# Other places for the chain's hops, the values' taps and the block solve in a gated-DeltaNet layer on eight cores

## The chip, the cores and the metric

The kernel runs on the 8 cores of one Trainium2 chip, as one program in which every core works on its own 64 of the 512 tokens. The metric is the device time of the slowest core in microseconds, median of several runs. Before the change it is 545.26 us (3 runs, 545.1 to 547.27).

A core has five engines that work side by side and are tied together by semaphores: TensorE (PE) for matmuls, VectorE (DVE), ScalarE (ACT), GpSimd (POOL), and SyncE (SP), which here only issues DMAs.

## The reference, cut to what matters

One layer: a gated DeltaNet mixer and a SwiGLU feed-forward block, each behind an RMSNorm. D_MODEL is 1024; there are 8 query/key heads and 16 value heads of 128 columns.

```python
proj = h @ w_in
qkv  = silu(causal_depthwise_conv(proj[..., :4096], conv_w))   # 4 taps along the tokens
z    = proj[..., 4096:6144]
q, k = l2norm(q), l2norm(k);  beta = sigmoid(b);  g = -exp(a_log) * softplus(a + dt_bias)
# chunked delta rule: inside a chunk a unit lower triangular system is solved,
# between chunks the state goes on
sol  = triangular_solve(L + eye, [v_beta, k_beta * exp(gc)])
def step(S, chunk):
    v_new = u_i - w_i @ S
    o = (q_i * exp(g_i)) @ S + attn_i @ v_new
    S = S * exp(g_last) + k_dec.T @ v_new
o = o * rsqrt(mean(o*o) + eps) * norm_w * silu(z)
x = x + o @ w_out
x = x + (silu(h @ w_gate) * (h @ w_up)) @ w_down;   out = rmsnorm(x, final_norm_w)
```

## The kernel before, in words

**Groups.** The 16 value heads are worked off as 8 groups g of 2 heads a that share one key head. Each core projects keys and values of all 512 tokens for a group (three tiles of 128 columns x 512 tokens: k, v0, v1) and queries, z and everything behind the state for its own 64 tokens. The tokens are cut in 4 chunks t of 128.

**A group on TensorE** (`delta_rule`, L961 on). The inverse of each chunk's triangular matrix is built in levels: blocks of 16 x 16 are solved on VectorE, and three levels of matmuls join them to 128. Level i of head a is one of eight "halves" n = 2i + a. In half n TensorE does the fill items of step `half n`, waits for the masked product `pmat` of VectorE, multiplies with it (L987, called P below, and L994, called Y), and then comes step `mid n` with its own fill. A fill item is a set of three matmuls of 128 x 512 (L746) that belongs to the projection of a coming group; in group 7, where nothing is left to project, it is a part of the output projection (L796). The table `FILL` sets one item in each `half` and each `mid`. A tile of 8 items ends in `mid3`, `mid7` and in the windows behind half 7; from group 2 on all tiles go through one PSUM bank, so the item in `half4` also waits until VectorE has taken the tile that ended in `mid3` out of it (L1515). The weights of the fill (`whi`, `wlo`) are cut in a high and a low part by GpSimd (L702, L704).

**The chain.** The state of group g - 1 goes from chunk to chunk while group g is worked on. Each chunk is a chain of hops that change engine: z (PE L920, copied to `zbuf` by ACT L1332), s (PE L927, then `state` by DVE, L1740 for chunk 0, L1742 behind it), k (PE L899, for the last chunk also L903, then `rbuf` by DVE L1729 and `attn` L1735), z again. The table `HOP_AT` names the step behind whose work a hop is issued on TensorE; VectorE goes by the same table. Every engine works in the order in which its instructions are written, so a hop that waits holds up all that is behind it.

**VectorE in half n** (`beside_level`): `pmat` L1797 first, then hops, tile evacuations, and then beside the level: own decay (half 0 and 1), one tap of the values' convolution in each of halves 1 to 3 (L1561 into `va`, after a first tap that ScalarE does with L1276), parts of the block solve of the next group in halves 3, 4 and 5 (products L1619 and sums L1624 over 64 x 64 and 64 x 512), a tap of the keys of group g + 2 in halves 5 to 7 (L1561 into `kf`, after a first one by ACT L1285).

**GpSimd** masks the decay rows of group g + 2 (L532, L535) between the splits of the weights; it waits there for a DMA (`dcmat`). Late in a group it makes `kdec` (L686).

**SyncE's queue** in group g, in order: the round trip of the unsolved blocks of g + 1 through HBM (L562, L567), the decay rows of g + 2 (L556), weights (L547), the round trip of the solved blocks of g + 1 (L573, wait, L576 into `packed`), weights. In front of group 0 the same stands for groups 0 and 1, between loads of 2 MB tiles; behind them come four tiles of 2 MB for the output projection (L625).

## Time and profile before

| | |
|---|---|
| median of 3 runs | 545.26 us |
| the profiled execution | 543.32 us, its span 541.5 us on core 6 (cores 528.9 to 541.5) |
| granted TensorE clock | 0.926 on core 6, 0.926 to 0.939 over the cores |
| TensorE busy, share of the span | 441.8 us, 82% |
| VectorE | 304.5 us, 56% |
| ScalarE | 240.7 us, 44% |
| GpSimd | 146.3 us, 27% |
| chain that ended last | PE 49%, DVE 29%, DMA 8%, issue 6%, ACT 5% |

Busy time is the time in which an engine executes; matmuls of TensorE are pipelined, so a busy TensorE can still be slow. The clock is a share of full speed: 1.00 is 2.4 GHz and 0.50 is 1.2 GHz. The chain is followed back from the last instruction, at each step to whatever released it. The span divides in about 143 us until group 1 begins (projections of q and z, group 0), groups 1 to 7 until 451 us, the close of group 7, the output projection and the feed-forward block.

### The profile page before, as it was taken

How to read it: one execution, taken by the hardware profiler on the slowest of the kernel's cores; microseconds unless marked ns; L12 is line 12 of the kernel's file. 1: busy time of each engine (PE TensorE's matmuls, PEld its weight loads, DVE VectorE, ACT ScalarE, POOL GpSimd, SP SyncE). 2: the span in 40 equal slices, each digit the busy share in tenths (PEclk: the TensorE clock that was granted, in tenths of full speed). 3: DMA queues.
4: the chain of work that ended last, by engine and by line, in shares of the span. 5: the costliest groups of instructions: out<-in, count | busy, mean ns of one | idle time of the engine just before them, and what ended most of it. 6: DMA issues, size and time to landing. Idle time of an engine off the chain costs nothing.

```text
span 541.5 us, 7005 instructions; the slowest of 8 cores (528.9 to 541.5 us)
## 1 busy us (share of the span) xinstructions
PE 441.8 (82%) x2439; PEld 319.4 (59%) x2439; DVE 304.5 (56%) x680; ACT 240.7 (44%) x603; POOL 146.3 (27%) x141
## 2 busy tenths in 40 slices
PE   1999539877868967885996788869698789899996
PEld 1757226656757856774885667658587456433332
DVE  2974357492688559658865965785685525200000
ACT  3536051557335644664574447446527434112111
POOL 2731050364054306415430641462401010000000
PEclk9999959979887997999799889889989789999999
DMA  8946566695330131122014112111103956989991
GB/s 203 350 159 228 187 219 234 183 337 218 96 101 10 40 122 40 50 78 82 10 41 121 40 48 80 44 47 41 45 1 87 364 201 191 347 318 345 341 367 51
DMA packets 30194, 82.17 MB, mean 152 GB/s; under 512 B 19344, under 2 KB 20304, under 8 KB 26704
## 3 DMA queue, kind: packets, MB, share of 16 engines
q1 hardware_dynamic: 30160, 81.73, 45.7%
q8 instruction: 20, 0.33, 0.2%
q14 instruction: 14, 0.11, 0.1%
HBM read 76.70 MB, written 5.01 MB: 151 GB/s over the span
## 4 chain that ended last, share of the span: by engine, by line
PE 49%; DVE 29%; DMA 8%; issue 6%; ACT 5%; SPq 1%; POOL 1%; DVEq 0%; ACTq 0%; POOLq 0%
PE bank L746 12%; PE bank L1133 7%; DVE blk_t L1619 6%; DVE va L1561 5%; PE bank L1154 4%; PE bank L994 3%; PE bank L899 3%; PE bank L781 3%; PE bank L796 3%; DVE amat L1594 3%; DVE pmat L1797 3%; DMA dcmat<-decay_rows 2%; PE bank L1019 2%; DMA solved<-blk_x 2%; PE bank L987 2%
## 5 line engine op out<-in xcount | busy, mean ns | idle before, releaser
L1359 ACT CAST yr<-bank 128x256 fp32r<-128x256 f32 (+1 forms) x128 | 55.1, 483 | 139.4 <-PE bank L994 139.3
L746 PE MATMUL bank<-h_hi,wlo 128*128 128x512 f32 x192 | 93.3, 486 | 26.4 <-DVE raw L1515 12.8
L746 PE MATMUL bank<-h_hi,whi 128*128 128x512 f32 x192 | 80.5, 419 | 0.0
L746 PE MATMUL bank<-h_lo,whi 128*128 128x512 f32 x192 | 80.3, 418 | 0.0
L1561 DVE SCALAR_TENSOR_TENSOR va<-raw,cols,va 128x512 f32<-128x512 f32 x48 | 44.2, 947 | 46.2 <-ACT va L1276 46.2
L702 POOL CAST whi<-wraw 128x512 fp32r<-128x512 f32 x47 | 37.9, 806 | 117.6 <-PE bank L746 94.5
L704 POOL TENSOR_TENSOR wlo<-wraw,whi 128x512 fp32r<-128x512 f32 x47 | 65.1, 1384 | 3.8
L746 PEld LDWEIGHTS bank<-h_hi,wlo 128*128 128x128 f32 x192 | 40.1, 209 | 39.2 <-DVE raw L1515 17.6
L899 PE MATMUL bank<-state,kf 128*128 128x256 f32 x42 | 18.3, 526 | 41.8 <-DVE state L1742 24.1
L994 PE MATMUL bank<-yr,pmat 128*128 128x256 f32 (+1 forms) x256 | 45.8, 306 | 1.7 <-DVE pmat L1797 1.7
L746 PEld LDWEIGHTS bank<-h_hi,whi 128*128 128x128 f32 x192 | 39.1, 204 | 9.4
L994 PEld LDWEIGHTS bank<-yr,pmat 128*128 128x128 f32 x256 | 40.1, 215 | 5.1 <-DVE pmat L1797 2.1
L746 PEld LDWEIGHTS bank<-h_lo,whi 128*128 128x128 f32 x192 | 40.1, 209 | 4.7 <-issue 0.2
L987 PEld LDWEIGHTS bank<-pmat,yr 128*128 128x128 f32 x192 | 32.8, 218 | 14.0 <-issue 6.3
L532 POOL COPY qhat<-dcmat 128x128 f32<-128x128 f32 x7 | 3.3, 475 | 128.0 <-DMA dcmat<-decay_rows 128.0
L899 PEld LDWEIGHTS bank<-state,kf 128*128 128x128 f32 x42 | 7.7, 229 | 50.2 <-DVE state L1742 29.8
L987 PE MATMUL bank<-pmat,yr 128*128 128x128 f32 x192 | 31.5, 292 | 2.3 <-DVE pmat L1797 1.8
L1797 DVE TENSOR_TENSOR pmat<-bank,cst 128x512 fp32r<-128x512 f32 x48 | 32.6, 678 | 1.3 <-PE bank L994 0.9
L686 POOL TENSOR_TENSOR kdec<-ktok,cd 128x512 f32<-128x512 f32 x16 | 18.1, 1152 | 50.4 <-PE bank L927 50.4
L1133 PE MATMUL bank<-big,h 128*64 128x512 f32 x64 | 28.3, 595 | 0.0
L1729 DVE SCALAR_TENSOR_TENSOR rbuf<-bank,gates,vn 128x128 f32<-128x128 f32 x48 | 14.6, 346 | 22.8 <-PE bank L899 10.4
L1889 DVE TENSOR_TENSOR acts<-bank,sg 128x256 f32<-128x256 f32 (+1 forms) x6 | 2.4, 402 | 44.5 <-ACT sg L1446 44.5
(221 smaller groups left out, 849.9 us busy)
## 6 DMA issues: line engine op xcount, KB each, us to landing
big<-in_wide_tiles SPq DMA_DIRECT2D x6, 2048.0 KB, 14.6
wraw<-in_kv_tiles SPq DMA_DIRECT2D x23, 512.0 KB, 3.7
late<-in_ffn_tiles SPq DMA_DIRECT2D x5, 2048.0 KB, 15.7
big<-in_out_tiles SPq DMA_DIRECT2D x4, 2048.0 KB, 21.0
big<-in_ffn_tiles SPq DMA_DIRECT2D x4, 2048.0 KB, 11.3
dcmat<-decay_rows SPq DMA_DIRECT2D x8, 512.0 KB, 4.0
unsolved<-amat SPq DMA_DIRECT2D x8, 512.0 KB, 4.1
last<-in_ffn_tiles SPq DMA_DIRECT2D x2, 2048.0 KB, 13.4
```

The source lines that it names most:

```text
L702: nc.gpsimd.tensor_copy(whi[slot][:, :, :], wraw[n % RAW_RING][:, ks, :]).then_inc(hi_ready, 1)
L704: nc.gpsimd.tensor_tensor(wlo[n % RAW_RING][:, ks, :], wraw[n % RAW_RING][:, ks, :], whi[slot][:, :, :].bitcast(F32), ALU.subtract).then_i ...
L746: mm = nc.tensor.matmul(bank[stream_bank(st)][:, :], w, r[:, k, :], start=(k == 0 and j == 0), stop=(k == KD - 1 and j == 2))
L899: mm = nc.tensor.matmul(chain_in, kf[g % KF_RING][:, t, :], state[:, :, :].rearrange("p a i -> p (a i)"), start=True, stop=True)
L987: mm = nc.tensor.matmul(b4[a][:, t, :], yr[:, a, t, 1, :], pmat[:, a, t, :], start=True, stop=True)
L994: mm = nc.tensor.matmul(dst, pmat[:, a, t, :], src, start=True, stop=True)
L1133: mm = nc.tensor.matmul(bank[c % 3][j * OWN:(j + 1) * OWN, 0:width], h2[:, k % HALF, k // HALF, :], slot[:, k, cols], start=(n == 0), stop ...
L1154: mm = nc.tensor.matmul(bank[Y_BANK][hf * OWN:(hf + 1) * OWN, :], acts[:, k0 + k, :], by_rows(slot)[:, k, hf * COLS:(hf + 1) * COLS], star ...
L1359: op = nc.scalar.copy(yr[:, a, 2 * hf:2 * hf + 2, 0:parts, :], pair[:, :, 0:parts, :])
L1561: nc.vector.scalar_tensor_tensor(out=acc, in0=src, scalar=cw[:, g, 1 + tile, j:j + 1], in1=acc, op0=ALU.mult, op1=ALU.add).then_inc(done i ...
L1619: nc.vector.tensor_tensor(tmp, wide(first), wide(second), ALU.mult).then_inc(solve_step, 1)
L1797: nc.vector.tensor_tensor(pmat[:, a, :, :], b4[a][:, :, :], over_tiles(LEVEL0 + i - 1), ALU.mult).then_inc(pm_done, 1)
```

## The change

Four edits:

1. **Hops.** z goes from `half n` to `mid n` (n = 0, 2, 4, 6), behind the fill of `mid n`. k goes from `mid1`, `mid3`, `mid5` to a new step `start2`, `start4`, `start6`: on TensorE behind the fill of `half n` and ahead of the wait for `pmat`; on VectorE behind the evacuation and ahead of what stands beside the level. s and o stay.
2. **Taps of the values.** The first taps leave ScalarE (L1276, an ACTIVATE) for VectorE (a TENSOR_SCALAR in half 0), and the other three go from halves 1, 2, 3 to 0, 1, 2.
3. **Block solve.** Its last product and sum (64 x 512) become a fourth part, in half 6 in place of half 5.
4. **Prologue.** The round trips and rows for groups 0 and 1 are issued on ScalarE's queue, not SyncE's. ScalarE's instructions change order: `silu_k(1)` comes ahead of `decay(1)`, and `decay(1)` and the q evacuations come behind the solved round trip of group 0. The gates z are copied and get their Silu in one instruction over 128 x 1024 in group 0, half 6 (a new semaphore `sz_done`). VectorE evacuates the tile (0, 2) ahead of the first solve.

```diff
-HOP_AT = {("z", 0): "half0", ("s", 0): "half1", ("k", 1): "mid1", ("z", 1): "half2", ("s", 1): "half3", ("k", 2): "mid3",
-          ("z", 2): "half4", ("s", 2): "half5", ("k", 3): "mid5", ("z", 3): "half6", ("o", 3): "half7"}
+HOP_AT = {("z", 0): "mid0", ("s", 0): "half1", ("k", 1): "start2", ("z", 1): "mid2", ("s", 1): "half3", ("k", 2): "start4",
+          ("z", 2): "mid4", ("s", 2): "half5", ("k", 3): "start6", ("z", 3): "mid6", ("o", 3): "half7"}
-V_TAPS = (1, 2, 3)
+V_TAPS = (0, 1, 2)
-SOLVE_PARTS = (3, 4, 5)
+SOLVE_PARTS = (3, 4, 5, 6)
...
@@ SyncE, ahead of group 0
-            load_blocks(0)
-            load_rows(1)
             sp.wait_ge(big_used, 1)
             load_wide(0, 4)
             load_kv_tile(5)
-            load_solved(0)
...
@@ TensorE
                     fill(f"half{n}")
+                    chain_at_step(f"start{n}")
                     pe.wait_ge(pm_done, g * HALVES + n + 1)
...
@@ ScalarE, ahead of group 0
                 take_a(0, a)
+            load_blocks(act, 0)
+            load_rows(act, 1)
+            act.preload_act_table_set(SILU_SET)
+            silu_k(1)
+            act.preload_act_table_set(NLE_SET)
+            evac_q(1)
+            take_keys(1)
+            evac_z(0)
+            load_solved(act, 0)
+            for c in range(2):
+                evac_qt(c)
             for a in range(2):
                 for first in range(0, NT, DECAY_TILES):
                     decay(1, a, first)
-            act.preload_act_table_set(SILU_SET)
-            silu_k(1)
-            evac_q(1)
-            take_keys(1)
-            evac_z(0)
-            for c in range(2):
-                evac_qt(c)
             for n in range(1, NZ):
                 evac_z(n)
-            act.preload_act_table_set(NLE_SET)
...
-                    if n < 2:
-                        first_taps_v(g, n)
...
                     if g == 0 and since == 1:
+                        nc.scalar.activation(sz[:, :, :], sz[:, :, :], ACT.Silu).then_inc(sz_done, 1)
...
@@ VectorE
+            def first_taps_v(g, a):
+                evacuated(dve, STREAM.index(("kv", (g, 1 + a))))
+                if g > 0:
+                    dve.wait_ge(vt_done, g * 2 - 1 + a)
+                nc.vector.tensor_scalar(va[:, a, :], raw[:, 1 + a, PADC:PADC + T], cw[:, g, 2 + a, PADC:CONV], None, ALU.mult).then_inc(v_first, 1)
...
-            for part in range(3):
+            evac_kv(0, 2)
+            for part in range(4):
                 solve(0, part)
-            evac_kv(0, 2)
...
+                    if n == 0:
+                        for a in range(2):
+                            first_taps_v(g, a)
...
-                        chain_at_step(f"mid{n - 1}")
                     evac_with(f"half{n}")
+                    chain_at_step(f"start{n}")
                     beside_level(n)
```

TensorE's queue in group 4, from the hop s of half 3 on (`h_hi`, `h_lo` are the split activations, `wlo2` and `whi1` the weights of the tile that begins with the item of `half4`, `kf3` the keys of group 3). Before:

```order
L927 MATMUL bank7<-zbuf_126,kdec_105 128x128 x2
L746 MATMUL bank6<-h_hi_82,wlo1_88 128x512
L746 MATMUL bank6<-h_lo_83,whi0_90 128x512
L746 MATMUL bank6<-h_hi_82,whi0_90 128x512
L899 MATMUL bank7<-state_127,kf3_110 128x256
L746 MATMUL bank6<-h_hi_82,wlo2_89 128x512
L746 MATMUL bank6<-h_lo_83,whi1_91 128x512
L746 MATMUL bank6<-h_hi_82,whi1_91 128x512
```

After:

```order
L924 MATMUL bank7<-zbuf_126,kdec_105 128x128 x2
L743 MATMUL bank6<-h_hi_82,wlo1_88 128x512
L743 MATMUL bank6<-h_lo_83,whi0_90 128x512
L743 MATMUL bank6<-h_hi_82,whi0_90 128x512
L743 MATMUL bank6<-h_hi_82,wlo2_89 128x512
L743 MATMUL bank6<-h_lo_83,whi1_91 128x512
L743 MATMUL bank6<-h_hi_82,whi1_91 128x512
L896 MATMUL bank7<-state_127,kf3_110 128x256
```

The hop k of chunk 2 stood between the items of `mid3` and `half4`; it now stands behind both.

VectorE's queue in group 4, from the second part of the solve to the hop k of chunk 3 (`blk_a`, `blk_x`, `blk_t`, `blk_u` belong to the block solve of group 5, `kf2` to the keys of group 6). Before:

```order
L1797 TENSOR_TENSOR pmat_101<-bank1,cst_49 128x512
L1619 TENSOR_TENSOR blk_t_121<-blk_a_119,blk_x_120 64x512
L1624 TENSOR_REDUCE blk_u_122<-blk_t_121 64x64
L1619 TENSOR_TENSOR blk_t_121<-blk_x_120,blk_u_122 64x512
L1624 TENSOR_REDUCE blk_x_120<-blk_t_121 64x8x8
L1561 SCALAR_TENSOR_TENSOR kf2_109<-raw_93,cols_52,kf2_109 128x512
L1797 TENSOR_TENSOR pmat_101<-bank0,cst_49 128x512
L1742 SCALAR_TENSOR_TENSOR state_127<-state_127,gates_54,bank7 128x128 x2
L1729 SCALAR_TENSOR_TENSOR rbuf_125<-bank7,gates_54,vn_75 128x128 x2
L1735 SCALAR_TENSOR_TENSOR attn_124<-bank7,cc_72,dg0_112 128x64 x2
```

After:

```order
L1801 TENSOR_TENSOR pmat_101<-bank1,cst_49 128x512
L1619 TENSOR_TENSOR blk_t_121<-blk_a_119,blk_x_120 64x512
L1624 TENSOR_REDUCE blk_u_122<-blk_t_121 64x64
L1554 SCALAR_TENSOR_TENSOR kf2_109<-raw_93,cols_52,kf2_109 128x512
L1801 TENSOR_TENSOR pmat_101<-bank0,cst_49 128x512
L1743 SCALAR_TENSOR_TENSOR state_127<-state_127,gates_54,bank7 128x128 x2
L1730 SCALAR_TENSOR_TENSOR rbuf_125<-bank7,gates_54,vn_75 128x128 x2
L1736 SCALAR_TENSOR_TENSOR attn_124<-bank7,cc_72,dg0_112 128x64 x2
L1619 TENSOR_TENSOR blk_t_121<-blk_x_120,blk_u_122 64x512
L1624 TENSOR_REDUCE blk_x_120<-blk_t_121 64x8x8
```

The last product and sum of the solve have gone from half 5 to behind the chain's `rbuf` and `attn` in half 6.

## Rows read from the trace of the kernel before

**Rows 1.** Waits, whole kernel: engine line waited for, total us, times, longest.

```profile
POOL qhat L532 <- DMA dcmat<-decay_rows: 128.0, 7, 26.4
...
DVE va L1561 <- ACT va L1276: 46.2, 16, 7.9
...
PE bank L899 <- DVE state L1742: 24.1, 13, 3.5
```

**Rows 2.** Windows, groups 1 to 5, group 4, group 7: us, busy (instructions) by engine, clock, DMA.

```profile
142.92:384.40 241.48, 195.55 (x1126) 165.72 (x1126) 171.50 (x367) 128.34 (x335) 92.50 (x87) 0.92 0.20 60
287.24:335.88 48.64, 38.77 (x226) 33.01 (x226) 34.06 (x74) 25.72 (x67) 18.09 (x17) 0.93 0.20 60
420.85:450.73 29.88, 25.36 (x129) 15.59 (x129) 11.74 (x26) 11.89 (x27) 2.04 (x2) 0.83 0.68 252
```

**Rows 3.** Timeline of TensorE, group 4: start, us, instruction, [idle before].

```profile
304.81 1.22 PE L899 MATMUL bank<-state,kf 128*128 128x256 f32 x2 [3.15 <-DVE state L1742]
305.47 0.99 PE L746 MATMUL bank<-h_hi,wlo 128*128 128x512 f32 x1
...
307.11 0.95 PE L987 MATMUL bank<-pmat,yr 128*128 128x128 f32 x4
...
319.68 0.56 PE L994 MATMUL bank<-yr,pmat 128*128 128x128 f32 x4
```

**Rows 4.** Timeline of VectorE, group 4, and one first tap of the prologue.

```profile
38.52 0.47 DVE L1568 TENSOR_SCALAR kf<-raw,cols 128x512 f32<-128x512 f32 x1
...
291.17 0.75 DVE L1561 SCALAR_TENSOR_TENSOR va<-raw,cols,va 128x512 f32<-128x512 f32 x1 [3.52 <-ACT va L1276]
...
310.69 1.12 DVE L1619 TENSOR_TENSOR blk_t<-blk_x,blk_u 64x512 f32<-64x512 f32 x1
...
312.44 0.73 DVE L1561 SCALAR_TENSOR_TENSOR kf<-raw,cols,kf 128x512 f32<-128x512 f32 x1
...
315.36 0.61 DVE L1729 SCALAR_TENSOR_TENSOR rbuf<-bank,gates,vn 128x128 f32<-128x128 f32 x2 [1.07 <-PE bank L903]
...
316.27 1.27 DVE L1561 SCALAR_TENSOR_TENSOR kf<-raw,cols,kf 128x512 f32<-128x512 f32 x1
```

**Rows 5.** Timeline of GpSimd, group 4.

```profile
302.11 1.29 POOL L704 TENSOR_TENSOR wlo<-wraw,whi 128x512 fp32r<-128x512 f32 x1
...
314.96 2.04 POOL L686 TENSOR_TENSOR kdec<-ktok,cd 128x512 f32<-128x512 f32 x2
```

**Rows 6.** Timeline of ScalarE, group 4.

```profile
310.63 0.72 ACT L1285 ACTIVATE kf<-raw,cols 128x512 f32<-128x512 f32 x1
```

**Rows 7.** Timeline of SyncE's queue, group 4.

```profile
314.49 3.63 SPq L576 DMA_DIRECT2D packed<-solved  x8
```

**Rows 8.** Timeline of TensorE, group 7 and the first instruction behind it.

```profile
428.14 1.22 PE L899 MATMUL bank<-state,kf 128*128 128x256 f32 x2 [3.12 <-DVE state L1740]
...
431.20 1.12 PE L987 MATMUL bank<-pmat,yr 128*128 128x128 f32 x4
...
450.73 1.09 PE L1005 MATMUL bank<-cst,yr 128*128 128x128 f32 x8
```

**Rows 9.** Timeline of VectorE, group 7.

```profile
424.74 0.75 DVE L1561 SCALAR_TENSOR_TENSOR va<-raw,cols,va 128x512 f32<-128x512 f32 x1 [4.53 <-ACT va L1276]
```

**Rows 10.** Timeline of TensorE and VectorE, prologue and group 0.

```profile
77.06 1.12 PE L818 MATMUL bank<-cst,kf 128*128 128x128 f32 x4 [15.36 <-ACT kf L1241]
...
134.58 1.29 DVE L1684 TENSOR_TENSOR pmat<-packed,cst 128x512 fp32r<-128x512 f32 x2 [9.83 <-DMA packed<-solved]
```

**Rows 11.** Timeline of SyncE's queue, prologue and group 0.

```profile
53.67 0.33 SPq L562 DMA_DIRECT2D unsolved<-amat  x1
60.88 2.85 SPq L567 DMA_DIRECT2D blk_a<-unsolved  x8
...
98.63 0.34 SPq L556 DMA_DIRECT2D dcmat<-decay_rows  x1
...
129.61 3.64 SPq L576 DMA_DIRECT2D packed<-solved  x8
```

More of the change, by code:

```diff
@@ L429, in build @@
         qs_done = sem("qs_done")
+        sz_done = sem("sz_done")
         qsq_done = sem("qsq_done")
@@ L535, in mask_rows, with load_rows, load_blocks, load_solved @@
                 ops.tensor_tensor(dcmat[:, a, :, :], dcmat[:, a, :, :], over_tiles(UNSEEN), ALU.add).then_inc(arg_done, 1)
+        def load_rows(queue, g):
+            if g > 0:
+                queue.wait_ge(dg_done, 2 * g)
+            queue.dma_start(dcmat[:, :, :, :].rearrange("p a t i -> p (a t) i"),
+                         decay_rows[2 * NT * g:2 * NT * (g + 1), :].unsqueeze(0).to_broadcast([P, 2 * NT, P])).then_inc(rows_in, 16)
+        def load_blocks(queue, g):
+            queue.wait_ge(a_done, 2 * g + 2)
+            queue.dma_start(unsolved.rearrange("m x -> (m x)")[0:P * 2 * NT * P].rearrange("(p x) -> p x", p=P),
+                         amat[g % 2][:, :, :, :].rearrange("p a t i -> p (a t i)")).then_inc(unsolved_out, 16)
+            queue.wait_ge(unsolved_out, 16 * (g + 1))
+            blocks = unsolved[:, 0:BASE * 2 * NT * P].rearrange("m (r q i) -> m q r i", r=BASE, i=P)[:, :, :, 0:BASE]
+            for m in range(BLOCKS):
+                queue.dma_start(blk_a[m * 2 * NT:(m + 1) * 2 * NT, 0:BASE * BASE].rearrange("q (r i) -> q r i", i=BASE),
+                             blocks[m, :, :, :]).then_inc(blocks_in, 16)
+        def load_solved(queue, g):
+            queue.wait_ge(solve_step, SOLVE_STEPS * (g + 1))
+            queue.dma_start(solved, blk_x[:, 0:BASE * BASE]).then_inc(solved_out, 16)
+            queue.wait_ge(solved_out, 16 * (g + 1))
+            for m in range(BLOCKS):
+                queue.dma_start(packed[m * BASE:(m + 1) * BASE, :, :],
+                             solved[m * 2 * NT:(m + 1) * 2 * NT, :].rearrange("q (i j) -> i q j", j=BASE)).then_inc(packed_in, 16)
         block = ctx.enter_context(nc.Block())
@@ L600, in _ @@
             sp.wait_ge(rows_out, 16)
-            load_rows(0)
+            load_rows(sp, 0)
             sp.wait_ge(squares_in_bank, 1)
@@ L617, in _ @@
             for g in range(GROUPS - 1):
-                load_blocks(g + 1)
+                load_blocks(sp, g + 1)
                 if g + 2 < GROUPS:
-                    load_rows(g + 2)
+                    load_rows(sp, g + 2)
                 if g == 0:
@@ L634, in _ @@
                     if u == 0:
-                        load_solved(g + 1)
+                        load_solved(sp, g + 1)
             def load_ffn(i):
@@ L1361, in delta_rule @@
                     for kind, t in HOP_AT:
-                        if g > 0 and kind == "z" and HOP_AT[kind, t] == f"half{n}":
+                        if g > 0 and kind == "z" and HOP_AT[kind, t] == f"mid{n}":
                             hop(g - 1, kind, t)
-                    if n < 2:
-                        first_taps_v(g, n)
                     if n in DECAY_HALVES and g + 2 < GROUPS:
@@ L1663, in solve @@
                         summed(rows_of(blk_x, o + 4 * BASE, 4)[:, :, 0:4], tmps[s], True)
-                else:
+                elif part == 2:
                     after(13)
```

38 lines of the change are left out of this document (7 added, 31 removed).

## The prediction, on record before the changed kernel ran

> **What bounds the kernel now.** I read the chain that ended last first: TensorE 49% and VectorE 29% of it say that no single engine bounds the layer, but a relay between two. Then the windows by group [rows 2]: groups 1 to 5 take 241.48 us, 48.30 each, of which TensorE works 39.1; about 9 us a group is waiting. Group 7 takes 29.88 us at a granted clock of 0.83, though its work is small. Then the waits [rows 1]: VectorE waits 46.2 us in 16 pieces for ScalarE's first taps, 5.8 us a group; TensorE waits 24.1 us in 13 pieces in front of the hop k; GpSimd waits 128.0 us in 7 pieces for the decay rows, 18 us a group, and only then splits the weights. Last the timelines of group 4, which begins at 287.24. VectorE starts its first tap after 3.52 us of idleness [rows 4], and everything behind it is late by that; so the hop k of chunk 2 starts at 304.81 behind 3.15 us of idle TensorE, whose clock is then low: the fill item at 305.47 takes until 307.11, 1.64 us, about twice what a fill item takes at full clock [rows 3]. The last Y (half 7) starts at 319.68, 32.4 us into the group, and what follows it (windows, close of the group) is not touched by the change.
>
> All sums are against the profiled execution, 543.32 us (span 541.5, 1.8 around it); the median of the runs is 1.94 higher, and I add that at the end.
>
> **Groups 1 to 5: first part.** Taken from VectorE's path: the wait for ScalarE's taps, 5.8 us a group. Added: two TENSOR_SCALAR at 0.47 [rows 4], 0.94 us. VectorE would run some 4 us ahead, the hop k of chunk 1 would find its state ready, and ScalarE loses 2 x 0.74 us, which nobody waited for. But k of chunk 2 now stands behind one more fill item, that of `half4`. Its weights come from GpSimd, whose L704 ends at 302.11 + 1.29 = 303.40 [rows 5], and GpSimd's time hangs on the decay rows' DMA [rows 1], which is issued early in the group and does not move with the taps. I take 302.6 (302.2 to 303.4, as VectorE then stands less in GpSimd's way). The clock will be low after such an idle stretch, so the item takes 1.64 us: k of chunk 2 at 304.24, only 0.57 ahead of 304.81. P, which came behind k and the item (307.11), follows k directly after 0.66: 304.90, 2.2 us ahead.
>
> **Second part.** z of chunk 2 is now behind the fill of `mid4`, so ScalarE makes its copy later and its first tap of the keys (310.63 + 0.72 [rows 6]) hardly moves, and VectorE's tap at 312.44 becomes 311.4. With `pmat` and `state` (0.6 each) behind that tap, k of chunk 3 starts near 312.5; its `rbuf` starts 1.0 later, at 313.5, where the trace has 315.36. Then `rbuf` and `attn` 0.9, and now also the last product and sum of the solve, 310.69 to 312.44, 1.75 us [rows 4], the tap (0.73, or 1.27 beside GpSimd's work) and `pmat` 0.6. The product meets GpSimd's `kdec`, 2.04 us from 314.96 [rows 5]: the tap beside it took 1.27 us in place of 0.73. I count up to 1.02 (one of `kdec`'s two instructions) on top. So the last Y comes at 317.6 to 319.1; I take 318.4, 1.3 us ahead of 319.68, 31.16 us into the group. As this end hangs on the group's start by way of GpSimd, shorter groups gain less: the mean group is 48.30, group 4 is 48.64 [rows 2], so on average -0.94. TensorE will wait some 2.7 us ahead of that Y, and in about half of the groups find the low clock behind it; the three items and Y at half speed cost 1.5, so +0.75. **Groups 1 to 5: -0.2 each, -1.0 in all.** Bounds of a group: -2.5 (all of VectorE's 5.8 - 0.94 less the part of GpSimd) and +2.2.
>
> The Trainium skill ("SBUF — State Buffer", "SBUF: two separate sides") says that VectorE and GpSimd share a port pair as an exclusive lock, held for the whole instruction, which a VectorE operation with two SBUF inputs needs and a tensor_reduce does not. The trace agrees: 1.27 against 0.73 us for one tap [rows 4], beside `kdec` [rows 5]. By that rule the product that was moved can wait for one `kdec` instruction and its sum cannot.
>
> **The solved round trip.** The solve ends about 2.5 us later relative to the rest. `packed` is issued at 314.49 for 3.63 us [rows 7], 2.0 after the solve's end at 312.44. After the change: end at 316.5 to 317, issued until 322.5, landed near 324; spread_solved comes behind the windows. In group 0 VectorE starts it 1.33 us after the issue ends (129.61 + 3.64, 134.58 [rows 10, 11]). It stays hidden with about 1 us to spare; if the cover is gone it costs what is missing, 1 to 2 us a group.
>
> **Group 6: -0.2** (-1.2 to +0.4). No masks there, TensorE could run 4 us ahead, but the spread of `packed` bounds its end, and the solve ends no earlier.
>
> **Group 7.** Its work has no projection, no solve and no split, so what VectorE's wait of 4.53 us [rows 9] starts is not made good by anything: 3.12 us of idle TensorE at k of chunk 1 (428.14), then the low clock until near 437. P behind it starts at 431.20 [rows 8]. Without the wait VectorE has `state` by 425.2, k comes at 425.8, P at about 426.2: 5.0 ahead. The stretch that was slow (428 to 437, 8.7 us of work at half speed, 4.4 at full) gives 4 more if the clock stays high. Full-speed work of the group is 20 to 21 us; with the remaining waits at the hops (0.7 us each, and up to 1) I take 22.4 in place of 29.88: **-7.5** (-9.5 to -5; 0 if the clock falls anyway and the hops in `mid` make up for it).
>
> **Prologue and group 0.** TensorE idles 15.36 us before 77.06 for the keys of group 1, as ScalarE does `silu_k(1)` behind the masked rows; that wait goes, and TensorE has its keys some 8 us earlier. But the q evacuations and `decay(1)` now stand on ScalarE behind the wait for the solved round trip (near 81), and behind them the three z evacuations, so TensorE's z work and VectorE's q convolution come as before or up to 5 later. Group 1 begins when `packed` has landed, which is behind four tiles of 2 MB: issued 129.61, VectorE idle 9.83 [rows 10, 11]. The tiles are issued right behind the rows of group 2 (98.63), and those behind VectorE's own decay. **+0.5** (-2.5 to +3). Extra: one table load of 1.28 us, off the path.
>
> The solved and unsolved trips for group 0 leave SyncE's queue: issued 53.67, taken up 60.88 [rows 11], 7.2 us behind wide tiles. "DMA: Bandwidth & Descriptors", "Queues, rings and completion order", of the Trainium skill says that each issuing engine has its own row of rings and a DMA engine changes between rows by packets; by that the trip would take nearer 4 us, and the -2.5 end would be the likelier one.
>
> The close, output projection and feed-forward block are TensorE-bound, and their loads are issued as slots come free.
>
> **Sum:** +0.5 - 1.0 - 0.2 - 7.5 = -8.2, own execution 535.1, **median 537.1 us**.
>
> **Rivals.**
> (a) *The steady groups gain too.* If GpSimd's masks come early with the rest, or k of chunk 2 is not held by the item of `half4`, each group gains 2.5, the bound above: -8.2 - 5 x 2.3 = -19.7, **525.6**. For it: 5.8 us of waiting goes in each. Against: GpSimd's 128.0 us of waits for the DMA.
> (b) *Slower: k of chunk 2 behind the item.* The hop sits behind weights that GpSimd delivers late (303.40 or later), k at 305 or more; the solve's product in half 6 waits for `kdec`, the last Y comes after 321, at the low clock: +2.2 a group. Five groups give +11, with the rest +4.0: **549.3**. It turns the sign where a group loses over (7.5 + 0.2 - 0.5)/5 = 1.4 us. For it: only 0.57 us was gained at k; against: P is 2.2 ahead.
> (c) *The gain of group 7 is taken by loads.* DMA is busy at 0.68 in this window [rows 2]; if the feed-forward weights don't come earlier, the 7.5 is waited off: -0.7, **544.5**.
> (d) *ScalarE's queue holds the prologue.* While ScalarE waits for its round trips nothing behind moves; if z and q come 6 us late and push group 1: +6 in place of +0.5, **542.6**.
>
> **Numbers.** Forecast 0.52, (a) 0.20, (b) 0.10, (c) 0.08, (d) 0.10. A measurement of this kernel can tell about 0.5%, 2.7 us, from no change: faster means under 542.5. The forecast gives 0.48 of faster and 0.04 of same; (a) 0.20 faster; (d) half and half; (c) same 0.08; (b) slower. Faster 0.73, same 0.17, slower 0.10. The range 528 to 546 leaves out (b) and the far end of (a). The forecast's own range, from the terms' bounds, is 532 to 542.
>
> **What would show it.** Group 7's window near 22 us at a clock over 0.9, no idle in front of its first k. In groups 1 to 5 no wait of `va`, but TensorE idle some 1 to 2 us in front of the item of `half4` on GpSimd's `wlo`, and some 2 to 3 us in front of the last Y on `pmat`; lengths 48 +- 1. First k of the prologue before 70. It is wrong if TensorE waits for `packed` at a group's end, if L899 of chunk 2 starts later than 17.5 us into the group, or if group 1 begins after 146.

## The result, and the profile after

| | before | changed |
|---|---|---|
| median | 545.48 us (4 runs) | 560.89 us (4 runs, 557.15 to 564.34) |
| ratio of the changed kernel to before | | 1.0274, 95% interval 1.0199 to 1.035 |
| profiled execution | 543.32 us | 564.34 us |
| spans of the cores | 528.9 to 541.5 us | 528.9 to 562.6 us |
| granted clock of the slowest core | 0.926 | 0.883 |

The change made the kernel 2.7% slower, where 1.5% faster was forecast. One core is as fast as the fastest before, one is 34 us slower. In some executions of any kernel the cores of one die run at a lower granted clock and the time is some per cent longer; all ratios here leave these executions out, all medians have them in. The page of the slowest core, core 3:

```profile
span 562.6 us, 7006 instructions; the slowest of 8 cores (528.9 to 562.6 us)
## 1 busy us (share of the span) xinstructions
PE 455.8 (81%) x2439; PEld 329.9 (59%) x2439; DVE 295.1 (52%) x696; ACT 233.4 (41%) x588; POOL 132.1 (23%) x141
```

TensorE does the same 2439 matmuls in 455.8 us, against 441.8. VectorE has more instructions and less busy time. So the new time is not work: 14 us of it are the same matmuls at a lower clock, and the rest is waiting.

**Where it is.** The windows cut both executions at the same instruction, the transposes that follow the last Y of a group. The rows are: group 0's end to group 1's, then four groups, the step to group 6's end, the step to group 7's, and the rest. Columns as in [rows 2]. Before, core 6:

```profile
125.24:180.52 55.28, 43.31 (x257) 36.52 (x256) 34.49 (x75) 25.45 (x66) 19.39 (x19) 0.88 0.28 85
180.52:372.54 192.02, 155.14 (x902) 131.37 (x901) 136.95 (x293) 102.73 (x268) 73.17 (x69) 0.93 0.20 60
372.54:414.10 41.56, 35.96 (x221) 30.71 (x220) 26.29 (x68) 21.94 (x56) 9.61 (x9) 0.96 0.08 22
414.10:450.73 36.63, 31.31 (x175) 20.33 (x173) 16.67 (x35) 17.92 (x43) 2.04 (x2) 0.86 0.68 241
```

Changed, core 3:

```profile
128.42:192.13 63.71, 45.43 (x257) 37.43 (x256) 32.28 (x77) 24.41 (x63) 17.73 (x19) 0.79 0.32 96
192.13:397.59 205.46, 168.84 (x902) 140.79 (x901) 127.42 (x300) 99.12 (x260) 64.04 (x68) 0.85 0.18 56
397.59:436.59 39.00, 35.63 (x220) 30.36 (x219) 27.28 (x69) 21.09 (x54) 8.83 (x8) 0.96 0.06 18
436.59:471.62 35.03, 29.76 (x174) 20.33 (x172) 17.30 (x37) 17.10 (x41) 2.04 (x2) 0.90 0.74 250
```

The differences are +3.2 until group 0's last Y, +8.4, +13.4, -2.6, -1.6, and +0.2 for what is left: 21 us, the difference of the two executions. The +8.4 is only in part group 1: that group begins at 151.89, against 142.92 before [rows 2], so 5.8 of it stand ahead of group 1 and 2.6 in it. In the four steady groups the clock is 0.85 against 0.93, and the same 902 matmuls are busy for 13.7 us longer. That is the whole 13.4.

**Who waits now.** The waits of core 3 (total us, times, longest):

```profile
DVE rbuf L1730 <- PE bank L896: 37.0, 14, 5.9
...
DVE pmat L1685 <- DMA packed<-solved: 26.9, 7, 14.9
...
PE bank L743 <- POOL wlo L701: 21.6, 6, 5.2
...
PE bank L992 <- DVE pmat L1801: 13.7, 7, 2.3
```

The 46.2 us for ScalarE's taps [rows 1] are gone, and of TensorE's 24.1 for `state` 3.7 are left. In their place TensorE waits 21.6 us for GpSimd's weights, and VectorE 37.0 us (10.4 before) for the hop k that now stands behind those weights.

**One steady group.** TensorE in group 4 of the slowest core, which begins at 308.32:

```profile
314.63 0.59 PE L896 MATMUL bank<-state,kf 128*128 128x256 f32 x2
...
323.83 0.47 PE L743 MATMUL bank<-h_hi,wlo 128*128 128x512 f32 x1 [3.65 <-POOL wlo L701]
...
324.60 0.60 PE L896 MATMUL bank<-state,kf 128*128 128x256 f32 x2
324.85 0.93 PE L985 MATMUL bank<-pmat,yr 128*128 128x128 f32 x4
...
338.67 0.92 PE L992 MATMUL bank<-yr,pmat 128*128 128x128 f32 x4 [2.26 <-DVE pmat L1801]
```

and VectorE's wait for the hop k behind that item:

```profile
325.24 0.61 DVE L1730 SCALAR_TENSOR_TENSOR rbuf<-bank,gates,vn 128x128 f32<-128x128 f32 x2 [4.33 <-PE bank L896]
```

k of chunk 1 runs without a wait, P starts 16.5 us into the group (19.9 before [rows 3]) and the last Y at 30.35 (32.4 before). Up to there the change gains 2.1 us in this group, 1.0 in the mean of groups 2 to 5 of the two slowest cores. Then come the windows of the same two kernels, from the last Y to the transposes and from there to the next group. Before (group 4, core 6):

```profile
319.68:324.01 4.33, 3.55 (x22) 2.50 (x21) 2.24 (x3) 1.88 (x5) 2.06 (x2) 1.00 0.29 87
324.01:335.88 11.87, 10.17 (x73) 9.05 (x71) 8.32 (x22) 9.26 (x29) 2.10 (x3) 1.00 0.10 35
```

Changed (group 4, core 3):

```profile
338.67:345.73 7.06, 6.28 (x22) 4.33 (x23) 2.19 (x4) 1.70 (x4) 1.88 (x2) 0.52 0.34 86
345.73:359.26 13.53, 11.85 (x72) 10.71 (x70) 7.96 (x22) 9.25 (x29) 1.90 (x2) 0.87 0.05 17
```

The same 22 matmuls at 0.52 in place of 1.00, 7.06 us in place of 4.33, and the next stretch begins low too: 20.6 us in place of 16.2. So 2.1 us is gained, 4.4 is lost, and the group takes 51 us. It is not this group alone. Over all cores and groups 2 to 5, the stretch from the last Y to the transposes takes 4.3 to 4.5 us in all 32 cases before, and 5.7 to 7.3 us in 23 of the 32 now. On core 0 of the same execution the two waits are shorter, and at neither does the clock fall at once; in this group it falls 3 us behind the Y, after a third wait of 0.78 us:

```profile
301.32 0.47 PE L743 MATMUL bank<-h_hi,wlo 128*128 128x512 f32 x1 [3.04 <-POOL wlo L701]
...
302.33 0.75 PE L985 MATMUL bank<-pmat,yr 128*128 128x128 f32 x4
...
314.78 0.66 PE L992 MATMUL bank<-yr,pmat 128*128 128x128 f32 x4 [1.60 <-DVE pmat L1801]
...
317.81 0.80 PE L743 MATMUL bank<-h_hi,wlo 128*128 128x512 f32 x1 [0.78 <-DVE raw L1508]
```

In the other three of groups 2 to 5 it stays high there (4.4 us from the last Y to the transposes), and from transposes to transposes core 0's groups take 44.4 to 46.0 us, core 3's 50.7 to 52.0. That is the spread between the cores.

### The profile page after: what moved, and what is told of

It reads as the page before. It is cut to its first block, busy times and chain, and to the rows that moved or that the text cites. A ratio compares the mean times of both kernels' runs of the same rounds, so it can differ in the third digit from the quotient of the medians.

```text
span 562.6 us, 7006 instructions; the slowest of 8 cores (528.9 to 562.6 us)
## 1 busy us (share of the span) xinstructions
PE 455.8 (81%) x2439; PEld 329.9 (59%) x2439; DVE 295.1 (52%) x696; ACT 233.4 (41%) x588; POOL 132.1 (23%) x141
## 4 chain that ended last, share of the span: by engine, by line
PE 45%; DVE 16%; DMA 15%; SPq 4%; POOL 4%; issue 4%; ACT 3%; ACTq 2%; DVEq 0%; POOLq 0%
PE bank L743 10%; PE bank L1131 7%; DMA unsolved<-amat 6%; DMA dcmat<-decay_rows 4%; DVE blk_t L1619 4%; PE bank L1152 3%; PE bank L992 3%; DMA solved<-blk_x 3%; SPq L553 3%; PE bank L793 3%; PE bank L778 2%; DVE amat L1594 2%; POOL dcmat L536 2%; PE bank L985 2%; PE bank L1017 2%
## 5 line engine op out<-in xcount | busy, mean ns | idle before, releaser
L743 PE MATMUL bank<-h_hi,wlo 128*128 128x512 f32 x192 | 94.0, 489 | 44.1 <-POOL wlo L701 21.6
L743 PE MATMUL bank<-h_hi,whi 128*128 128x512 f32 x192 | 83.4, 434 | 0.0
L743 PE MATMUL bank<-h_lo,whi 128*128 128x512 f32 x192 | 83.2, 433 | 0.0
L699 POOL CAST whi<-wraw 128x512 fp32r<-128x512 f32 x47 | 34.0, 723 | 146.4 <-PE bank L743 116.7
L701 POOL TENSOR_TENSOR wlo<-wraw,whi 128x512 fp32r<-128x512 f32 x47 | 61.9, 1317 | 3.8
L992 PE MATMUL bank<-yr,pmat 128*128 128x256 f32 (+1 forms) x256 | 46.8, 309 | 13.7 <-DVE pmat L1801 13.7
L992 PEld LDWEIGHTS bank<-yr,pmat 128*128 128x128 f32 x256 | 38.6, 213 | 17.7 <-DVE pmat L1801 16.8
L743 PEld LDWEIGHTS bank<-h_hi,whi 128*128 128x128 f32 x192 | 40.9, 213 | 10.1
L985 PEld LDWEIGHTS bank<-pmat,yr 128*128 128x128 f32 x192 | 30.8, 208 | 9.8 <-DVE pmat L1801 4.9
L1554 DVE SCALAR_TENSOR_TENSOR va<-raw,cols,va 128x512 f32<-128x512 f32 x48 | 33.9, 749 | 0.0
L985 PE MATMUL bank<-pmat,yr 128*128 128x128 f32 x192 | 33.7, 301 | 0.2 <-DVE pmat L1801 0.2
L1508 DVE TENSOR_TENSOR raw<-bank,rs_row 128x512 f32<-128x512 f32 x24 | 16.6, 690 | 22.9 <-PE bank L743 20.9
L683 POOL TENSOR_TENSOR kdec<-ktok,cd 128x512 f32<-128x512 f32 x16 | 17.2, 1097 | 45.3 <-PE bank L924 45.3
L1821 DVE SCALAR_TENSOR_TENSOR fmat<-bank,cst 128x512 fp32r<-128x512 f32 x16 | 10.9, 689 | 29.0 <-PE bank L1017 29.0
```

The source lines that it names most:

```text
L683: nc.gpsimd.tensor_tensor(kdec[:, a, :, :], ktok[g % 2][:, :, :], per_token(cd[:, g, a, :]), ALU.mult).then_inc(kdec_done, 1)
L699: nc.gpsimd.tensor_copy(whi[slot][:, :, :], wraw[n % RAW_RING][:, ks, :]).then_inc(hi_ready, 1)
L701: nc.gpsimd.tensor_tensor(wlo[n % RAW_RING][:, ks, :], wraw[n % RAW_RING][:, ks, :], whi[slot][:, :, :].bitcast(F32), ALU.subtract).then_i ...
L743: mm = nc.tensor.matmul(bank[stream_bank(st)][:, :], w, r[:, k, :], start=(k == 0 and j == 0), stop=(k == KD - 1 and j == 2))
L985: mm = nc.tensor.matmul(b4[a][:, t, :], yr[:, a, t, 1, :], pmat[:, a, t, :], start=True, stop=True)
L992: mm = nc.tensor.matmul(dst, pmat[:, a, t, :], src, start=True, stop=True)
```

## The experiments

Each was run in three rounds beside the kernel before on the same chip; the ratio is to that. All times of a single group are of the profiled execution. A group's length is from the transposes behind its last Y to the next ones, mean of groups 2 to 5 and of all cores where nothing else is said: 48.1 us before, 49.2 changed (51.4 on its slowest core).

### The prologue and the rest apart

**e1**, the fourth edit alone: in the changed kernel the three tables and the taps are as before.

```diff
+HOP_AT, V_TAPS = (1, 2, 3), SOLVE_PARTS in three parts, first_taps_v on ScalarE: all as before
```

> Only the fourth edit (round trips of groups 0 and 1 on ScalarE's queue, with ScalarE's new order). Theory A (the prologue alone costs what the traces show at the start of group 1, some 9 us on the slowest core, because ScalarE stands still for the round trip): 552 to 556 us, group 1 starting at 148 to 153 in place of 143, groups 1 to 5 unchanged at 48 us each. Theory B (the loss sits only in groups 1 to 5, a later start of group 1 is caught up by the slack of later waits): within 2 us of 545.

Measured: 555.17 us, ratio 1.0171 (1.0111 to 1.0232). Group 0's last Y ends at 131 to 137 us (118 to 127 before), the steady groups are as before, 48.4 us. From the end of group 0 on nothing is added: group 1 begins 17.4 us behind the transposes, in the mean of the cores, against 16.8 before. Theory A. The cause is read from ScalarE's queue on core 1:

```profile
50.62 0.36 ACTq L548 DMA_DIRECT2D unsolved<-amat  x1
...
64.49 8.88 ACTq L553 DMA_DIRECT2D blk_a<-unsolved  x8
73.41 2.08 ACTq L542 DMA_DIRECT2D dcmat<-decay_rows  x1
75.52 1.28 ACT L1314 ACT_TABLE_LOAD   x1 [23.84 <-issue]
```

ScalarE stands still for 23.84 us: 13.9 for the trip to HBM, 8.9 and 2.1 to issue nine DMAs. TensorE gets the keys of group 1 at 77.49, where before it was 77.06 [rows 10], and behind the solved round trip it waits for ScalarE a second time, 5.4 us.

**e10**, the order of ScalarE without its queue.

```diff
 (e1, and in it)
-            load_blocks(act, 0)
-            load_rows(act, 1)
-            load_solved(act, 0)
+            the three calls on sp, where they stood before
```

> Of the fourth edit only ScalarE's order, the copied z and VectorE's early evacuation of (0, 2); the round trips and rows stay on SyncE's queue. First three edits not made. Theory A (ScalarE standing still for the round trips is what costs in e1): TensorE has the keys of group 1 before 68 us in place of 76 to 77, the last Y of group 0 at 118 to 126 as before, ratio 0.985 to 1.003. Theory B (decay(1) and the z evacuations in the new order are late by themselves): the last Y of group 0 at 130 or later, ratio 1.01 to 1.02 as e1.

Measured: 548.02 us, ratio 0.9985 (0.9943 to 1.0026), no change. Group 0's last Y is at 119.5 to 129.2. So the queue costs and the order does not. The order gains nothing either, though TensorE has its keys at 60.84; the wait has another name. On the slowest core:

```profile
76.08 6.56 PE L781 MATMUL bank<-big,h_own 128*64 128x256 f32 x32 [5.31 <-DMA big<-in_wide_tiles]
91.65 5.61 PE L781 MATMUL bank<-big,h_own 128*64 128x256 f32 x32 [9.02 <-DMA big<-in_wide_tiles]
```

TensorE no longer waits for keys but for the 2 MB tiles that stand on SyncE's queue behind the round trips.

**e2**, the first three edits with the prologue of before.

```diff
 (the changed kernel, and in it)
-            load_blocks(act, 0); load_rows(act, 1); load_solved(act, 0), and ScalarE's new order
+            the prologue as before, on sp
```

> The first three edits, the prologue as before. Theory A (the steady groups lose by the fill item that waits for GpSimd ahead of the hop k, and by the low clock behind it): 549 to 556 us, groups at 50 to 51.5 us on the slow cores and 44.5 on fast ones, group 7 near 22 us. Theory B (the steady groups are slow only because the late prologue brings them into step with something else): groups under 48 us and 534 to 540 us in all.

Measured: ratio 1.0043 (0.9988 to 1.0097), median 553.57 us. The median of all ten executions lies in theory A's span, the ratio a little under it, and both are far from B's. The changed kernel's 2.7% is e1's 1.7%, this 0.4% and 0.6% more, which is inside the intervals: the parts nearly add. So the three edits that were meant for the groups bring nothing in all, and the question is which of them gives and which takes.

### The three edits for the groups

**e3**, the taps alone.

```diff
-V_TAPS = (1, 2, 3)
+V_TAPS = (0, 1, 2)
 (and first_taps_v on VectorE in half 0, as in the change; all else as before)
```

> Only the second edit: the values' first taps on VectorE and all taps half a level earlier; hops, solve and prologue as before. Theory A (the taps' move is the gain, the hops' places the loss): groups 1 to 5 shorter by 2 to 3 us each, as the hop k of chunk 2 stands ahead of the item that waits for GpSimd, group 7 near 23 us, 525 to 533 us in all. Theory B (GpSimd's masks bound the group whatever VectorE does, and TensorE's longer wait for them brings the low clock): groups 48 to 51, 540 to 552 us.

Measured: 522.19 us, **ratio 0.9554 (0.9485 to 0.9624)**. The steady groups take 44.4 us, group 7's step 29.6 us on every core. Theory A. The windows of its slowest core, in the cut used above:

```profile
182.60:357.98 175.38, 151.12 (x901) 127.73 (x900) 137.42 (x301) 97.86 (x260) 71.67 (x69) 0.95 0.23 66
357.98:397.14 39.16, 36.01 (x220) 30.50 (x219) 28.75 (x70) 20.71 (x54) 9.04 (x9) 0.96 0.08 22
397.14:426.77 29.63, 26.85 (x175) 17.88 (x173) 17.29 (x37) 16.78 (x41) 2.04 (x2) 1.00 0.80 294
```

One edit of the four is worth 4.5%, and the other three lose all of it and 2.7% more. The last Y of a group comes 28.2 us into it (31.9 before, all cores), and the stretch behind it takes 4.3 to 4.4 us everywhere. Group 0 gains nothing for group 1, though: its last Y is 3.5 us earlier in the mean of the cores, but group 1 begins 2.7 us later, as `packed` lands no earlier behind the four tiles of 2 MB [rows 11]. On core 0 VectorE waits 15.61 us for it, where it was 9.83 [rows 10]:

```profile
136.98 1.29 DVE L1684 TENSOR_TENSOR pmat<-packed,cst 128x512 fp32r<-128x512 f32 x2 [15.61 <-DMA packed<-solved]
```

**e4**, the hops alone.

```diff
-HOP_AT = {("z", 0): "half0", ... ("k", 1): "mid1", ... ("k", 2): "mid3", ...
+HOP_AT = {("z", 0): "mid0", ... ("k", 1): "start2", ... ("k", 2): "start4", ...
 (and the new step "start"; all else as before)
```

> Only the first edit: the places of z and k. Theory A (the hop k behind the item of half 4 is the loss): TensorE's wait for VectorE's taps stays, k comes later, groups 49 to 52 us, group 7 not shorter, 550 to 560 us. Theory B (the places of the hops are neutral, the loss comes with the taps being early and the clock falling): 543 to 547 us.

Measured: 551.52 us, ratio 1.0033 (0.9988 to 1.0078). This is theory B, at the edge of its range: groups are 48.5 us, group 6's step mostly 43 us in place of 40.4 and group 7's 31.7 in place of 34.7, and the hops' places alone are neutral. VectorE still waits 47.3 us for ScalarE's taps. My reading, for which no run was made: while VectorE is late, `state` is late too, and a hop that stands later loses little.

**e5**, the taps, and one hop of the table.

```diff
 (e3, and in it)
-("k", 2): "mid3"
+("k", 2): "start4"
```

> The taps on VectorE as in e3, and of the other edits only this: the hop k of chunk 2 goes from behind the item of mid 3 to behind the item of half 4. Theory A (this one place turns the gain: k waits with TensorE for GpSimd's wlo, VectorE stands some 4 us at rbuf behind it, and the solve and the last pmat come late): groups 1 to 5 at 48 to 51 us in place of e3's 44.4, 540 to 552 us (ratio to before 0.99 to 1.01), VectorE's wait for L899 over 25 us in all. Theory B (one place of one hop is worth under 1 us a group; the loss comes of the solve's part in half 6 beside kdec, or of z in mid): 520 to 527 us (ratio 0.955 to 0.965).

Measured: 541.38 us, ratio 0.986 (0.9789 to 0.9932), against e3's 0.9554: 3.1% for the place of one matmul pair in a group. Groups take 48.2 us. The waits of its slowest core show what the changed kernel's showed:

```profile
DVE rbuf L1729 <- PE bank L899: 39.0, 14, 7.5
PE bank L746 <- POOL wlo L704: 25.0, 6, 6.5
```

In e3 the same two are 6.5 us and 13.8 us. Theory A. The clock behind the last Y has no part in this: that stretch takes 4.3 to 4.4 us in all 32 cases, as in e3. It is the last Y itself that comes 32.0 us into a group, 3.8 later than in e3, because VectorE stands behind the hop. So there are two losses: this one, and the low clock, which comes behind the last Y only with more of the three edits.

**e6**, the taps, and the solve in four parts.

```diff
 (e3, and in it)
-SOLVE_PARTS = (3, 4, 5)
+SOLVE_PARTS = (3, 4, 5, 6)
```

> The taps on VectorE as in e3, and the solve's last product and sum in half 6 in place of half 5; hops as before. Theory A (the hop k of chunk 2 is the loss, the solve's part is small): ratio 0.950 to 0.970, the last Y of a group up to 1.5 us later or earlier. Theory B (the product beside kdec in half 6 holds the last pmat and brings the low clock): groups 2 to 5 us longer than e3's 44.4, ratio 0.98 to 1.005.

Measured: 535.83 us, ratio 0.9755 (0.9673 to 0.9837), between the two theories: 2% lost against e3. It is in two places. The steady groups are 45.0 us against 44.4; and the step from group 6's last Y to group 7's is 31.6 to 37.2 us where e3 has 29.6 on all cores. That is the solved round trip losing its cover, and the changed kernel shows it at the same place, on VectorE and TensorE:

```profile
433.28 0.68 DVE L1624 TENSOR_REDUCE blk_x<-blk_t 64x64 f32<-64x512 f32 x1
...
442.94 1.29 DVE L1685 TENSOR_TENSOR pmat<-packed,cst 128x512 fp32r<-128x512 f32 x2 [5.46 <-DMA packed<-solved]
```

```profile
444.89 1.97 PE L1035 MATMUL bank<-yr,fmat 128*128 128x128 f32 x8 [4.10 <-DVE fmat L1821]
...
448.93 1.12 PE L985 MATMUL bank<-pmat,yr 128*128 128x128 f32 x4
```

The solve ends at 434.0, `packed` is there 9 us later, TensorE waits 4.10 us and works on at the low clock (1.97 us for 8 matmuls that take 1.09 at full clock in group 4).

### GpSimd's wait and the clock

**e7**, the first three edits (e2), and the decay rows earlier on SyncE's queue.

```diff
         def load_blocks(queue, g, rows=None):
             ... dma_start(unsolved ...)
+            if rows is not None:
+                load_rows(queue, rows)
             queue.wait_ge(unsolved_out, 16 * (g + 1))
             ... eight block loads
...
-                load_blocks(sp, g + 1)
-                if g + 2 < GROUPS:
-                    load_rows(sp, g + 2)
+                load_blocks(sp, g + 1, g + 2 if 0 < g < GROUPS - 2 else None)
+                if g == 0:
+                    load_rows(sp, g + 2)
```

> The first three edits with the prologue of before, as in e2, and from group 1 on the decay rows are loaded ahead of SyncE's wait for the unsolved blocks, in place of behind the eight block loads. Theory A (GpSimd's late wlo is what TensorE and the hop k wait for): GpSimd's masks start 4 to 5 us earlier, TensorE's wait of 3 to 4 us ahead of the item of half 4 goes, groups 1 to 5 at 43 to 46 us in place of 51, ratio to before 0.94 to 0.96. Theory B (the low clock or VectorE's own work bounds the groups): under 2 us a group, ratio 0.985 to 1.005.

Measured: 532.52 us, ratio 0.9701 (0.9622 to 0.978), where e2 had 1.0043. TensorE's wait for `wlo` falls from 21.6 us in the changed kernel to 4.5 us (2 times), VectorE's for k from 37.0 to 18.8. The last Y comes 28.2 us into a group in place of 30.3, and the stretch behind it is over 5.6 us in 6 of 32 cases in place of 23. Groups take 45.3 us, as theory A says; the ratio is 1% above A's. Group 7's step keeps the exposed round trip (31.9 to 35.1 us), but e14 below takes that away and is no faster, so the 1% stays open.

**e9**, e2 with TensorE kept at work.

```diff
+WARM = (12, 8)
...
                 if k == 0:
                     stream_free(st)
+                if k == 0 and u == 1 and 1 < g < GROUPS - 1:
+                    for _ in range(WARM[0]):
+                        nc.tensor.matmul(bank[stream_bank(st)][:, :], h_hi[:, 0, 0:P], h_hi[:, 0, :], start=True, stop=True)
...
                     chain_at_step(f"start{n}")
+                    if n == HALVES - 1 and 0 < g < GROUPS - 2:
+                        pe.wait_ge(yr_copied, g * HALVES + n - 1)
+                        for _ in range(WARM[1]):
+                            nc.tensor.matmul(bank[2 + 2 * a][:, :], h_hi[:, 0, 0:P], h_hi[:, 0, :], start=True, stop=True)
                     pe.wait_ge(pm_done, g * HALVES + n + 1)
```

> As e2 (the first three edits, ratio 1.004), and in each steady group TensorE does 12 further matmuls of 128 x 512 while it would wait for wlo ahead of the item of half 4, and 8 while it would wait for the last pmat; their results are written over and never read, all else is as in e2. Theory A (the low clock behind these two waits costs some 3 to 4 us a group): no stretch at 0.5 there, groups 1 to 5 at 46 to 48 us in place of 51, ratio 0.97 to 0.985. Theory B (the clock is only a sign, the waits are set by GpSimd and VectorE whatever TensorE's speed): groups as in e2 or longer, ratio 0.995 to 1.02.

Measured: 534.72 us, **ratio 0.9707 (0.9617 to 0.9798)**, against e2's 1.0043. A hundred matmuls whose results nobody reads make the kernel 3.4% faster. The windows behind the last Y, in one group of core 4, cut as above:

```profile
268.87:273.31 4.44, 3.65 (x22) 2.62 (x23) 1.30 (x2) 1.69 (x4) 1.90 (x2) 1.00 0.14 19
273.31:285.18 11.87, 10.18 (x73) 9.05 (x71) 8.87 (x23) 9.13 (x29) 1.91 (x2) 1.00 0.22 63
```

16.3 us at a clock of 1.00, within 0.1 us of the kernel before (16.2), where the changed kernel takes 20.6. VectorE still waits 33.4 us for the hop k, and the last Y comes 30.3 us into a group as in the changed kernel, whose steady groups have the same code. Only the stretch behind it is short again, 4.3 to 4.5 us in all 32 cases, and groups take 46.6 us, where they took 49.2. So this part of the loss was not the waits alone but the clock that they brought. Theory A. The groups are still 2.2 us longer than e3's: that is the late last Y.

**e13**, e5 with the rows early. **e14**, e7 with the solve in three parts.

```diff
 (e5, and e7's edit of load_blocks)
...
 (e7, and in it)
-SOLVE_PARTS = (3, 4, 5, 6)
+SOLVE_PARTS = (3, 4, 5, 5)
```

> e5 (taps on VectorE and only the hop k of chunk 2 behind the item of half 4; ratio 0.986) with the rows loaded early. Theory A (the hop's place costs only because the item it stands behind waits for GpSimd): the loss of 3 per cent against e3 goes, ratio 0.945 to 0.96, groups 2 to 5 at 44.5 to 45.5 us as in e8. Theory B (the place costs by itself, one more item or VectorE's order): ratio 0.965 to 0.985.

> e7 (first three edits, rows early; ratio 0.970) with the solve's last product and sum back in half 5. Theory A (the part in half 6 costs by its round trip at the end of group 6 and a little in each group): the step from the last Y of group 6 to that of group 7 falls from 32 to 35 us to 27 to 30, ratio 0.95 to 0.96. Theory B (with the hops in their new places VectorE has no time for it in half 5, and the later z copies hold the rest): ratio 0.965 to 0.98.

Measured, e13: 527.39 us, ratio 0.9637 (0.9543 to 0.9731), groups 45.9 us. Of the 3.1% that the place of the hop cost in e5, 2.2% go with GpSimd's wait. What is left, against e8's 0.951, is 1.3%, with intervals that overlap. The ratio lies between the two theories, nearer to A's, and the groups 0.4 us above A's: A for the larger part, and a remainder for which nothing here was run. Measured, e14: 531.0 us, ratio 0.9696 (0.9625 to 0.9767), the same as e7. Group 7's step falls to 28 to 31 us, as theory A says, but groups 2 to 5 take 46.1 and group 6's step 38.4 to 40.0 us (37.6 in e7). That is theory B: with the hops in their new places the solve's last part costs the same in either half. The losses of e5 and e6 do not simply add, and I can't say more of that remainder.

### What the runs led to

**e8**, the taps and the rows early.

> The taps on VectorE as in e3 and the decay rows loaded early as in e7; hops, solve and prologue as before. In e3 TensorE still waits 2.4 us for wlo in each group. Theory A (that wait is on the path): groups at 42 to 43 us, ratio 0.93 to 0.95, faster than e3. Theory B (VectorE's chain of pmat, solve and taps bounds e3's groups): within 0.5% of e3, ratio 0.952 to 0.958.

Measured: 520.9 us, ratio 0.951 (0.9444 to 0.9577), on theory B's side: 0.4% better than e3, inside the intervals, with groups of 44.9 us against 44.4. With the hop k ahead of the item, TensorE's wait for `wlo` (5.0 us in all, 13.8 in e3) costs little.

**e11**, e8 with the rows early in group 0 too, and the output projection's tiles one by one.

```diff
-                if g == 0:
-                    for n in range(NZ):
-                        s = (n + 2) % SLOTS
-                        sp.wait_ge(big_used, n + 3)
-                        sp.dma_start(flat_cols(big[s]), out_tiles[n * P:(n + 1) * P, :]).then_inc(big_in[s], 16)
-                elif g == 1:
+                if 0 < g <= NZ:
+                    n = g - 1
+                    s = (n + 2) % SLOTS
+                    sp.wait_ge(big_used, n + 3)
+                    sp.dma_start(flat_cols(big[s]), out_tiles[n * P:(n + 1) * P, :]).then_inc(big_in[s], 16)
+                if g == 1:
```

> Taps on VectorE, rows early as in e8, now in group 0 too, and the four 2 MB tiles of the output projection are loaded one each in groups 1 to 4, in place of all in group 0 ahead of the solved round trip. Theory A (in every kernel so far the step from group 0 to 1 waits for packed behind these 8 MB): VectorE's wait of 10 to 15 us for packed goes, that step takes 44 to 47 us in place of 50 to 60, ratio 0.925 to 0.94. Theory B (HBM is busy at that time anyway or the tiles disturb the weights of groups 1 to 4): ratio 0.948 to 0.955 as e8.

Measured: 508.15 us, **ratio 0.9228 (0.9144 to 0.9313)**. Group 0's step to group 1 takes 43.5 to 45.3 us where every kernel without this edit took 50 to 65 (e8, the nearest, 49.7 to 56.7), and the wait for `packed` is 2.8 us in the whole kernel (19.2 in e8). It has two edits over e8, the tiles and the rows of group 2, and no run parts them. That step and the four groups behind it (cut 1 us short) on the slowest core, core 7:

```profile
123.30:168.20 44.90, 39.07 (x258) 33.37 (x257) 35.38 (x77) 23.58 (x63) 17.50 (x18) 0.92 0.39 125
168.20:347.50 179.30, 149.82 (x896) 125.81 (x895) 136.45 (x300) 97.69 (x260) 69.53 (x69) 0.95 0.32 97
```

**e12**, e11 with e10's order of ScalarE.

> e11 with the ScalarE order of e10. If e10's order gains 3 us or more at the start of group 0 and packed no longer holds group 1, this is the fastest, 2 to 6 us under e11; if the start of group 0 hangs on the unsolved and solved round trips of SyncE, it is within 1.5 us of e11.

Measured: 508.79 us, ratio 0.9251 (0.9182 to 0.932), as e11. That fits the expectation's second case, and e10's rows: the start of group 0 hangs on the round trips and wide tiles of SyncE's queue. e11 is the best version found: 7.7% faster than the kernel before, 10% faster than the changed one.

## Why the prediction was wrong, step by step

Cut by the prediction's own terms, slowest core against slowest core, the change is +9.0 us until group 1 begins (forecast +0.5), +17.5 in groups 1 to 5 (-1.0), +1.7 in group 6 and its close (-0.2), -7.2 in group 7 (-7.5), and +0.2 behind. Even with each term at its stated bad end (+3, +11, +0.4, -5) the sum is +9.4, a median of 554.7 us. The measured 560.89 lies outside, so the bounds of the two large terms were wrong too.

- **Groups 1 to 5, -0.2 each.** This is the step that failed most. The times inside the group were forecast well: P 17.7 us in (16.5 measured in group 4), last Y 31.2 us in (30.35), and the -0.94 for the last Y was -1.0 in the mean of groups 2 to 5. What failed is the low clock behind the last Y, put at 1.5 us in half of the groups. On the slowest core it was in every one of groups 1 to 5, over all cores in 23 of 32, and it cost 4.4 us in the group shown, because the clock stayed low for 10.8 us, over the windows' fill and the transposes too, not for the three items that were counted. I had the 0.83 clock of group 7 and its 9 us at half speed [rows 2, 8] before me, and did not use their length for this place. e9 is the test, and e2 against e9 the price: 3.4%. "What follows it is not touched by the change" was the wrong sentence: its instructions were not touched, its clock was.
- **Prologue and group 0, +0.5.** The step that failed is "TensorE has its keys some 8 us earlier". They came at 76.26 on core 3 against 77.06, where "before 70" was the sign asked for. `silu_k(1)` had left the masked rows' wait and stood behind another, the round trip, on the same engine. That is rival (d), at 0.10, with 6 us put on it; e1 measures 9.3 us (1.7%). A second part belongs to no rival: the other edits made group 0 shorter, and group 1 still had to wait for `packed` (e3), 14.90 us of VectorE's time on core 3 against 9.83. The Trainium skill ("DMA: Bandwidth & Descriptors", "Queues, rings and completion order") gives each issuing engine a row of rings of its own, on the same DMA engines as the other rows. The trip of near 4 us was the prediction's own step from that. The trip took from 50.62 to 64.49 in e1, with the DMA engines busy for 0.98 of that stretch, and 7.2 us at 0.79 before. A queue of its own did not make it short; that the shared load is the reason is likely from these numbers, and no run tests it alone.
- **Group 7, -7.5, and the close of group 6.** From its first P to the transposes group 7 took 29.88 us before and 22.7 now (448.93 to 471.62): the mechanism and the size were right. But the prediction let the close of group 6 nearly stand as it was. It took 6.75 us (414.10 to 420.85) and takes 12.3 now. The step that failed is the solved round trip "hidden with about 1 us to spare". It landed 9 us after the solve, where 7 to 7.5 were worked out, and the windows that should have covered it were too short in the last group, where nothing is left to fill them.
- **Rival (b), the hop behind GpSimd's item, 549.3.** It had the right sign, and its 2.2 us a group is near what the cores lost (3.4 in the four groups of the slowest, 1.1 over all cores). But that is luck in part, as its way was another: k at 17.8 us into the group or later and the last Y after 33.8. They came at 16.3 and 30.35, both earlier than before, and the loss stood behind them. TensorE's wait for the last `pmat` was forecast (some 2.7 us, measured 2.26). What both (b) and the forecast left out is that VectorE stands behind the same hop, 37.0 us in all. e3 and e7 price this: without that wait, or with half of it, the last Y comes 28.2 us into the group. (Its sum comes to +3.8, not +4.0.)
- **Rival (a), all gain -2.5 a group, 525.6 us.** The taps alone come out there: 522 us, by 3.7 us a group (e3), more than the bound of 2.5. It was there to be had, and the other edits hid it. One row was left out of the reading of the waits: `PE bank L899 <- DVE state L1740: 17.7, 7, 3.1`, TensorE's wait for k of chunk 1, which stands beside the 24.1 of [rows 1] and goes with the taps. And 525.6 is itself outside the range of 528 to 546, of which the prediction says that only the far end of (a) is left out.
- **The lock between VectorE and GpSimd.** The product in half 6 took 1.83 us in group 4 of core 3, beside `kdec`, against 1.12 [rows 4]: 0.7 in place of "up to 1.02". That term held.

The forecast had its gain in the right place, group 7, and its two large misses have one form: what a wait does to something else, the clock after it and the engine behind it.

## What to carry to other kernels

When a wait moves on TensorE, price what its clock can do behind it by the longest low stretch in the trace, not by the few instructions next to the wait; filling the wait with idle matmuls tells in one run how much of a loss is the clock. A hop that hands work to an in-order engine should not stand behind work that waits for a third engine: that place cost 3.1% here, and 1.3% when the third engine was early. Several edits with one sum should be timed one by one: here one was worth 4.5%, and together with three others it read as a loss.
